# LayerNorm stage: statistics of a later tile taken one conv_out product earlier, their variance two multiplies earlier

**Trace summary.** The page is one execution under the profiler, slowest core; times in us unless marked ns, Lnnn a source line. Parts: engine busy times, 40 slices in busy tenths (PEclk is TensorE's granted clock), DMA queues, the critical chain, the costliest instruction groups (busy, mean ns, idle before and its releaser), DMA issues.

```text
span 2490.3 us, 39672 instructions; the slowest of 8 cores (2483.1 to 2490.3 us)
## 1 busy us (share of the span) xinstructions
PE 2370.3 (95%) x12369; PEld 1143.3 (46%) x12614; DVE 1422.4 (57%) x2180; ACT 1082.5 (43%) x1711; POOL 742.0 (30%) x783
## 2 busy tenths in 40 slices
PE   5999999899999989898899998999999999999998
PEld 3544555444445545454444444444444444444443
DVE  4543665644425766666734445788778887732222
ACT  2213444555534555556632222555555555511111
POOL 4432555233320121212243332344343443300000
PEclk9999999999999999999899999999999999999999
DMA  8644773522122222221456544123322122355552
GB/s 196 197 111 105 143 151 108 145 68 68 54 52 45 40 51 44 46 49 43 87 153 179 157 137 135 35 74 87 78 69 60 53 73 55 86 185 162 191 188 101
DMA packets 181226, 252.84 MB, mean 102 GB/s; under 512 B 57184, under 2 KB 137952, under 8 KB 176928
## 3 DMA queue, kind: packets, MB, share of 16 engines
q1 hardware_dynamic: 161680, 208.09, 27.4%
q0 software_dynamic: 19344, 42.21, 10.8%
HBM read 196.79 MB, written 95.42 MB: 117 GB/s over the span
## 4 chain that ended last, share of the span: by engine, by line
PE 60%; issue 3%; ACT 3%; DVE 2%; POOL 1%; ACTq 0%; DVEq 0%; POOLq 0%
PE ps L37 55%; PE ps L1067 3%; PE ps L1050 1%; ACT cv L1609 1%; DVE cv L1617 1%; POOL at L979 1%; DVE ca L1617 1%; POOL ab L1533 1%; PE ps L127 1%; ACT ca L1597 0%; ACT rl L1126 0%; PE ps L1045 0%; ACT pT L1144 0%; ACT rq L1131 0%; DVE t_uT L132 0%
## 5 line engine op out<-in xcount | busy, mean ns | idle before, releaser
L37 PE MATMUL ps<-t_uT,wuv 128*128 128x512 bf16 x1380 | 330.6, 379 | 5.0 <-issue 0.8
L37 PE MATMUL ps<-t_uT,wua 128*128 128x512 bf16 x1380 | 331.0, 380 | 2.2 <-DVE hT L1417 0.7
L1533 POOL TENSOR_TENSOR ab<-sa,cv 128x512 bf16<-128x512 f32 x154 | 195.8, 1272 | 371.2 <-DVE cv L1617 305.2
L37 PE MATMUL ps<-wd,actt 128*128 128x512 bf16 x1254 | 286.5, 380 | 4.8 <-DVE ca L1617 3.3
L1617 DVE SCALAR_TENSOR_TENSOR cv<-ps,t_vecs,cv 128x512 f32<-128x512 f32 (+1 forms) x352 | 218.4, 662 | 125.7 <-ACT cv L1609 125.7
L37 PEld LDWEIGHTS ps<-t_uT,wuv 128*128 128x128 bf16 x1408 | 134.3, 98 | 181.8 <-issue 31.7
L1617 DVE SCALAR_TENSOR_TENSOR ca<-ps,t_vecs,ca 128x512 f32<-128x512 f32 (+1 forms) x352 | 217.2, 659 | 0.3 <-ACT ca L1597 0.3
L37 PEld LDWEIGHTS ps<-t_uT,wua 128*128 128x128 bf16 x1408 | 137.8, 98 | 166.9 <-issue 1.6
L1572 ACT ACTIVATE sa<-ca 128x512 f32<-128x512 f32 x154 | 97.1, 630 | 267.7 <-DVE ca L1617 128.0
L37 PEld LDWEIGHTS ps<-wd,actt 128*128 128x128 bf16 x1280 | 125.6, 98 | 155.7 <-issue 6.0
L1222 DVE TENSOR_TENSOR pT<-pT,E 128x1024 bf16<-128x1024 bf16 (+1 forms) x192 | 137.0, 713 | 87.8 <-ACT pT L1144 87.8
(11 more groups left out here) (160 smaller groups left out, 3681.1 us busy)
## 6 DMA issues: line engine op xcount, KB each, us to landing
act_scr<-ab SPq DMA_DIRECT2D x20, 1024.0 KB, 3.9
t_xt<-x SPq DMA_DIRECT2D x32, 512.0 KB, 6.5
xt<-x SPq DMA_DIRECT2D x32, 512.0 KB, 4.6
h_scr<-hT SPq DMA_DIRECT2D x32, 512.0 KB, 5.3
ht<-h_scr SPq DMA_DIRECT2D x32, 512.0 KB, 3.8
out<-ot SPq DMA_DIRECT2D x32, 512.0 KB, 2.6
v_scr<-t_vt SPq DMA_DIRECT2D x96, 128.0 KB
vb<-v_scr SPq DMA_DIRECT2D x12, 1024.0 KB, 6.9
```

The costliest lines, as they stand in the source:

```text
L37: ins = e.matmul(out, lhsT=l, rhs=m, start=(i == 0), stop=(i == n - 1))
L1533: e.tensor_tensor(out=ab[b][:, tt * 512:(tt + 1) * 512], in0=sa[k % NSA][:], in1=buf(n, cv, c0v)[:], op=ALU.mult).then_inc(p_ab, 1)
```

**Timings so far.**

| measure | value |
|---|---|
| time before, median of 3 (range) | 2489.72 us (2489.57 to 2490.81) |
| profiled execution: time | 2491.82 us |
| profiled execution: span of the slowest core | 2490.3 us |
| TensorE (PE) busy over the span | 2370.3 us (95%) |
| VectorE (DVE) busy | 1422.4 us (57%) |
| ScalarE (ACT) busy | 1082.5 us (43%) |
| GpSimd (POOL) busy | 742.0 us (30%) |
| spans of the eight cores | 2483.1 to 2490.3 us |
| granted TensorE clock, mean, by core | 0.984 to 0.986 |

**Reference program.**

```python
# S = 4096 tokens a core, D = 1024 channels; bf16 products, f32 sums in the kernel
u = rms_norm(h, norm_mix_g)
conv_a, conv_gate, q, k, v, gate_logits = split(u @ w_in)
z = conv_a * sigmoid(conv_gate)
z = depthwise_conv(z, conv_dw_w, conv_dw_b)            # 31 taps
mu, var = mean(z, channels), mean((z - mu)**2, channels)
z = silu((z - mu) * rsqrt(var + 1e-5) * conv_ln_g + conv_ln_b)
conv_out = z @ w_conv_out
...                                                    # attention, FFN with a 3-tap convolution
merged = sigmoid(gate_logits[A]) * conv_out + sigmoid(gate_logits[B]) * attn_out
```

**Modification.**

`stats` of the tile two further on stands behind the fifth conv_out product of a tile (counted from 1), not behind the sixth. On VectorE `ln_stat` of that tile stands behind the sixth multiply, not behind the eighth. The waits inside both, all arithmetic, and the list of ScalarE stay as they are.

```diff
@@ s1_pe @@
                         if 1 <= dc < 6:
                             gate(tt, dc + 2)
                         conv_out(tt, dc)
-                        if dc == 5 and tt + 2 < 8:
+                        if dc == 4 and tt + 2 < 8:
                             stats(tt + 2)
@@ s1_dve @@
                         if tt + 1 < 8 and dc < 4:
                             norm(tt + 1, 2 * dc)
                             norm(tt + 1, 2 * dc + 1)
-                    if tt + 2 < 8:
-                        ln_stat(tt + 2)
+                        if dc == 5 and tt + 2 < 8:
+                            ln_stat(tt + 2)
```

**Predicted.** The prediction took TensorE to set the pace to the end of the LayerNorm stage. Removing a 1.3 us wait in six tiles saves 8 us, giving 2482 us, range 2480 to 2486.

**Outcome.** New time over old: 0.9964, so close to no change.

With the change the kernel takes 2481.26 us (median of 8 executions), where the kernel before takes 2490.75 us (median of 8). The ratio is 0.9964, with a 95% interval of 0.995 to 0.9978: faster by about 9 us, by that interval between 5.5 and 12.5.

A forecast was written before the change was run, and what follows sets the result against it.

The forecast's parts named there:

- 1.3 us is lost in each of six tiles: LayerNorm stage, TensorE's fourth gate product waiting for the first sigmoid: 1.3 us a tile, 8 us over six tiles, all saved.
- the wait in the stage's first tile: LayerNorm stage, tile 0: the longest wait, 4.2 us, behind the statistics of tile 1, untouched by the change.
- the sigmoids move 3.9 us earlier: ScalarE in the LayerNorm stage: Ln, Exp and sigmoids 3.9 us earlier, the first sigmoid starting at about 614.3.
- 2.7 us to spare: First sigmoid of a tile: done near 615.0, 2.7 us before TensorE asks for it at 617.7.
- the statistics' move equal in cost: TensorE in the LayerNorm stage: the statistics matmuls stand one conv_out chain earlier, at equal cost.
- The strongest way to a slower kernel: LayerNorm stage: GpSimd slows VectorE, late multiplies hold conv_out products, 1.5 us in six tiles beyond the saving, about 2498 us; slower 0.03.
- The seventh multiply: VectorE in the LayerNorm stage: it slips by about 1 us to 610.2, and nothing on TensorE needs it soon.
- the later stages only shift: Stages behind the LayerNorm stage: they only shift; the forecast gave them no gain of their own.

**Why the prediction was right.**

The main cause of the gain: in six tiles of the LayerNorm stage TensorE no longer waits for the first sigmoid of the tile, which frees the PSUM bank of the tile's fourth gate product, because ScalarE's Ln and Exp ahead of that sigmoid get their variance earlier. Before, the fourth gate chain of such a tile followed the first conv_out chain after 3.06 us; with the change it follows after 1.72 us. TensorE's waits for the sigmoid fell from seven with 11.4 us to one with 4.2 us, and a tile takes 28.50 us, not 29.83. The stage, from its first to its last gate chain, took 235.3 to 236.6 us on the eight cores before and 227.1 to 228.6 after.

Point by point:

- It was predicted that 1.3 us is lost in each of six tiles, and that all of it goes: 8 us, to 2482. The tile shrank by 1.33 us, the stage by 8.2 us, and the kernel came to 2481.26 us. The distance between the starts of chains gave the right price. The recorded idle time, 1.17 us, would have given 7 us.
- It was predicted that the wait in the stage's first tile, behind the statistics of the second, stays. It is there, 4.2 us.
- It was predicted that the sigmoids move 3.9 us earlier and leave 2.7 us to spare. They moved 3.45 us against the first conv_out chain (from 2.22 us behind it to 1.23 us ahead), and the first ended about 2.3 us before TensorE needed it (608.47 plus about 0.69, against 611.42). The difference is the statistics matmuls: standing ahead of the sixth conv_out product, they delay it, so that the sixth multiply, behind which the mean and the variance stand, starts 8.30 us ahead of the next tile's first conv_out chain where it started 8.89 us ahead. With VectorE's mean and variance moved alone it still is 8.89 us ahead (600.69 against 609.58), and 2.9 us are to spare. The prediction called the statistics' move equal in cost; it is in TensorE's time, and it takes 0.6 us of the spare time.
- The strongest way to a slower kernel was that GpSimd, earlier, slows VectorE's variance operations and last multiplies. They ran beside GpSimd at their old lengths: the last step of the variance 0.69 us, two multiplies 1.35. The seventh multiply came about 1 us later, as predicted, and TensorE did not wait for it. It was the normalisations that GpSimd had slowed, and their relief is worth nothing: with GpSimd held late in the changed kernel they took 2.26 us again, yet the stage still took 227.2 to 228.4 us and the median core span was 2476.5 us, with the changed kernel itself at 2475.8 (56 spans, 2472.1 to 2480.3) and the kernel before at 2485.6.
- It was predicted that the later stages only shift. They also became shorter, by about 1.8 us. The next stage, attention, took 446.8 to 449.3 us from its first to its last query and key product on the eight cores before (mean 448.0), and 445.0 to 447.5 with the change (mean 446.2). The difference lies at its start. On every core of both kernels TensorE pauses for 3.6 to 3.75 us there; in the 7 us behind that pause the granted clock was 0.57 to 0.60 on four cores and 0.76 to 0.77 on the other four before, and 0.76 on four and 1.00 on four with the change. The prediction had no such term, and no run shows that the change causes it; the time stays inside the range of 2480 to 2486 with it or without it, so the number alone does not show the miss.

Which half of the change acts was settled by taking each alone. With only VectorE's mean and variance earlier the stage took 227.0 to 228.4 us and the median core span was 2476.4 us; with only the statistics matmuls earlier they were 235.3 to 236.8 and 2486.0 us, those of the kernel before. And with neither, but with two sigmoids put ahead of Ln and Exp on ScalarE, they were 227.0 to 228.6 and 2477.5. So what counted was the order on ScalarE relative to TensorE's need, and an early variance is one of two ways to mend it.

The Trainium skill, page "ScalarE: Activation LUTs", section "Table sets: the hidden batching unit", says that Ln and Exp lie in one table set and so need one load between them. The trace agrees: one load of 1.28 us ahead of Ln, none between Ln and Exp, and another 1.28 us ahead of the sigmoid. Both loads stand in the stretch that the sigmoids waited out.

The sum is then 8.2 us in the stage and about 1.8 behind it. The medians of all executions differ by 9.5 us, those that the ratio keeps by 9.0, and the median core spans by 9.8. Why attention started at a higher clock stays open: with the statistics matmuls moved alone, which left TensorE's seven waits for the sigmoid in place, attention also took only 446.7 to 447.0 us on the four cores granted 0.984 or more.

**What to carry to other kernels.**

When TensorE waits for an eviction, look at what stands ahead of it in the evicting engine's list, and then at what that one waits for: here a sigmoid stood behind Ln, Ln behind a variance, and the variance behind two multiplies that did not need to come first. Move the producer until the release comes before the need, and no further: 2.3 us to spare with the whole change and 2.9 with VectorE's part of it gave the same length of the stage. Price the wait by the distance between the starts of chains, not by the idle time in the trace alone.

**What the hardware showed that was not expected.**

Beside GpSimd's subtractions the first pair of VectorE's normalisations, which read both operands from SBUF as f32, took 2.25 to 2.37 us where it takes 1.28 alone. The multiplies and the variance's subtraction, which read one operand from PSUM, kept 0.69 us beside the same subtractions. The square of the mean, which reads only SBUF, kept 0.69 too, but it started 0.1 us ahead of GpSimd, and GpSimd's first subtraction took 1.6 us where 1.16 is the median. GpSimd's eight took 10.35 us together when they met both the square and the normalisations, 9.46 us when they met the square alone, and 9.90 us when, held late, they met the normalisations alone.

A wait of 4.17 us on TensorE was followed by a slower clock. The stretches of the stage's first tile in the kernel before, core 2, where the wait ended at 498.06; columns are the stretch, its length, busy time of TensorE, its weight loads, VectorE, ScalarE and GpSimd with counts, the granted clock, the DMA share and GB/s:

```profile
490.00:498.00 8.00, 3.61 (x16) 1.30 (x14) 2.84 (x5) 6.21 (x8) 6.33 (x6) 1.00 0.42 131
498.00:501.40 3.40, 3.34 (x9) 1.23 (x10) 2.96 (x3) 1.18 (x2) 3.40 (x3) 0.52 0.00 0
501.40:505.00 3.60, 3.60 (x17) 1.66 (x17) 1.46 (x3) 0.68 (x1) 0.59 (x1) 0.98 0.00 0
```

Behind the wait the granted clock fell to 0.52, the lower level of 1.2 GHz, and the chain of eight matmuls took 3.51 us where it otherwise takes 1.89. Behind the waits of 1.17 us in the later tiles the chains took 1.89 us with the clock at 1.00, so inside the stage the change won those waits and nothing beside them. Behind the pauses of 3.6 to 3.75 us ahead of attention the mean clock of the next 7 us was anything from 0.57 to 1.00: pauses alike in length were not followed by the same clock.
